# Two products per block for 68 items of the first table, with the halves of a bank added by ScalarE and VectorE

### What does this kernel compute?

```python
def _peer(x, w_q, sub_keys, u_table, v_table):
    ...
        q = (xb @ w_q).reshape(t, PEER_HEADS, 2, PEER_HALF)
        s = jnp.einsum('thpd,hpkd->thpk', q, sub_keys).astype(jnp.float32)
        top_s, top_i = lax.top_k(s, K)
        ...
        best_s, best_pos = lax.top_k(cand_s.reshape(t, PEER_HEADS, K * K), K)
        idx = jnp.take_along_axis(cand_i.reshape(t, PEER_HEADS, K * K), best_pos, axis=-1)
        gate = jax.nn.softmax(best_s, axis=-1).astype(xb.dtype)
        h = jax.nn.gelu(jnp.einsum('thkd,td->thk', u_table[idx], xb), approximate=False)
        return jnp.einsum('thk,thkd->td', gate * h, v_table[idx])
```

### What was edited?

Each of the first 68 items of the first table (WIDE) gets a PSUM bank of its own, one of three in turn. TensorE makes two products per block instead of three: WH against the high and low tokens side by side (448 columns, into both halves of the bank), and WL against the high tokens (224 columns, into the first half). ScalarE copies the second half to SBUF, VectorE adds it to the first half in PSUM, and ScalarE takes Gelu of the sum, one item behind. The sums stand between VectorE's steps of the selection, one per 2000 columns of work (48 in all), then five together after the choice, then one ahead of each of its low halves. Item j on TensorE waits for the Gelu of item j-3. The loops over these items are written out, some small results of the selection lie in PSUM, and the banks of neighbours move.

```diff
+SUM_EVERY = 2000
+WIDE = 4 * HOT_AT
+U_BANKS = (2, 0)
...
+        rest_u = at("rest_u", [P, 2, TD], F32, 4096)
...
+        ti_ps = PS[:, 4, 0:LISTS * TOPK].bitcast(U32).rearrange("p (l k) -> p l k", k=TOPK)
...
+            def hidden(j):
+
+                act.wait_ge(sem("u_sum"), late_at("u_sum", j + 1))
+                A(HS[:, j, :], PS[:, j % 3, 0:TD], ACT.Gelu).then_inc(sem("u_out"), 1)
+
+            def wide_item(j):
+
+                act.wait_ge(w_used, U0 + j + 1)
+                nc.scalar.copy(rest_u[:, j % 2, :], PS[:, j % 3, TD:2 * TD]).then_inc(sem("u_rest"), 1)
+                if j:
+                    hidden(j - 1)
+                split_high_dyn(U0, j // RING * RING + RING + j % RING, j % RING)
...
+            def wide_item(j):
+
+                slot = (U0 + j) % RING
+                if j < 3:
+                    wait("list_out", LISTS - 3 + j)
+                else:
+                    wait("u_out", late_at("u_out", j - 2))
+                pe.wait_ge(w_lo, U0 + j + 1)
+                both = PS[:, j % 3, 0:2 * TD].rearrange("p (a s) -> p a s", a=2)
+                for k in range(KC):
+                    mm(both, WH[:, slot, k * P:(k + 1) * P], XHL[:, :, k, 0:TD], start=(k == 0), stop=False)
+                    last = mm(PS[:, j % 3, 0:TD], WL[:, slot, k * P:(k + 1) * P], XH[:, k, 0:TD], start=False,
+                              stop=(k == KC - 1))
+                last.then_inc(w_used, 1)
...
+            def item_sum():
+
+                j = summed[0]
+                summed[0] += 1
+                wait("u_rest", late_at("u_rest", j + 1))
+                V.tensor_tensor(PS[:, j % 3, 0:TD], PS[:, j % 3, 0:TD], rest_u[:, j % 2, :], ALU.add).then_inc(
+                    sem("u_sum"), 1)
+
+            def behind(columns):
+
+                passed[0] += columns
+                if passed[0] >= SUM_EVERY and summed[0] < 4 * (IJG_AT - 1):
+                    passed[0] -= SUM_EVERY
+                    item_sum()
...
+                link(V.tensor_copy(top_ps, bv[:, t]))
+                last = V.tensor_tensor(be[:, t], top_ps, bv[:, t, :, 0:1].broadcast_to([P, PH, TOPK]), ALU.subtract)
+                behind(512)
...
+            while summed[0] < 4 * IJG_AT + 1:
+                item_sum()
             U0 = FIRST["u"]
             dve.wait_ge(w_lo, U0 + W0)
             for j in range(W0, W1):
+                item_sum()
                 slot = (U0 + j) % RING
                 dve.wait_ge(w_hi, U0 + j + 1)
                 dve.wait_ge(w_used, U0 + j + 1 - RING)
...
-            wait("u_bank_free", 2 * HOT_AT)
+            while summed[0] < WIDE:
+                item_sum()
+            wait("u_out", late_at("u_out", WIDE))
```

More of the change, by code:

```diff
@@ L88 @@
     "ijgT_ready": ("pth_ready", 1),
+    "u_rest": ("kksq_ready", 4),
+    "u_sum": ("yc_ready", 2),
+    "u_out": ("growth_ready", 2),
 }
@@ L330, in bass_blocks @@
         iota_ps = PS[:, 3, S:S + P]
+        ti_ps = PS[:, 4, 0:LISTS * TOPK].bitcast(U32).rearrange("p (l k) -> p l k", k=TOPK)
+        bp_ps = PS[:, 5, 0:PH * TOPK].bitcast(U32).rearrange("p (l k) -> p l k", k=TOPK)
+        bai_ps = PS[:, 6, 0:PH * TOPK].bitcast(U32).rearrange("p (l k) -> p l k", k=TOPK)
+        bbi_ps = PS[:, 6, P:P + PH * TOPK].bitcast(U32).rearrange("p (l k) -> p l k", k=TOPK)
+        top_ps = PS[:, 7, 0:PH * TOPK].rearrange("p (l k) -> p l k", k=TOPK)
         found = PS[:, 4:8, :].rearrange("p b n -> p (b n)")
@@ L994, in u_evac @@
                 act.wait_ge(w_used, U0 + 4 * i + 2 * half + 2)
-                A(HS[:, bass.ds(4 * i + 2 * half, 2), :], PS[:, half, :].rearrange("p (j s) -> p j s", j=2)[:, :, 0:TD],
+                A(HS[:, bass.ds(4 * i + 2 * half, 2), :], PS[:, U_BANKS[half], :].rearrange("p (j s) -> p j s", j=2)[:, :, 0:TD],
                   ACT.Gelu).then_inc(sem("u_bank_free"), 1)
@@ L1043, in split_high_dyn @@
                 nc.scalar.copy(WH[:, slot, :], RAW[:, slot, :]).then_inc(w_hi, 1)
-            with act.Fori(0, IJG_AT - 1) as i:
-                u_body(i)
+            def hidden(j):
[7 more added lines that the diff above has]
+                split_high_dyn(U0, j // RING * RING + RING + j % RING, j % RING)
+            act.wait_ge(sem("x2_stored"), 16)
+            for j in range(4 * (IJG_AT - 1)):
+                wide_item(j)
             act.wait_ge(sem("bv_ready"), late_at("bv_ready", 1))
             A(be[:, :, :, :], be[:, :, :, :], ACT.Exp).then_inc(sem("bexp_ready"), 1)
-            with act.Fori(IJG_AT - 1, IJG_AT) as i:
-                u_body(i)
+            for j in range(4 * (IJG_AT - 1), 4 * IJG_AT):
+                wide_item(j)
             act.wait_ge(sem("ijg_ready"), late_at("ijg_ready", 1))
@@ L1065, in _ @@
                         sem("chosen_landed"), 16)
[L1066 to L1070, removed]
+            nc.scalar.copy(IT[:, :], PS[:, 4, 0:TD])
+            nc.scalar.copy(JT[:, :], PS[:, 4, S:S + TD])
+            nc.scalar.copy(GH[:, :], PS[:, 5, 0:TD]).then_inc(sem("ijgT_ready"), 1)
+            for j in range(4 * IJG_AT, WIDE):
+                wide_item(j)
+            hidden(WIDE - 1)
             u_body(HOT_AT, parks=0)
@@ L1759, in u_body @@
                     if c % 2 == 0:
-                        pe.wait_ge(sem("u_bank_free"), 2 * i + (c // 2 - 1)) if not isinstance(i, int) or i else wait("list_out", LISTS - 3 + c // 2)
+                        if isinstance(i, int) and i == HOT_AT:
+                            wait("u_out", late_at("u_out", WIDE - 2 + c // 2))
+                        else:
+                            pe.wait_ge(sem("u_bank_free"), 2 * i + (c // 2 - 1 - 2 * HOT_AT))
                     pe.wait_ge(w_lo, 4 * i + (U0 + c + 1))
@@ L1767, in u_body @@
                         last = split([(wh, XH[:, k, 0:TD]), (wh, XL[:, k, 0:TD]), (wl, XH[:, k, 0:TD])],
-                                     PS[:, c // 2, (c % 2) * S:(c % 2) * S + TD], k == 0, k == KC - 1)
+                                     PS[:, U_BANKS[c // 2], (c % 2) * S:(c % 2) * S + TD], k == 0, k == KC - 1)
                     last.then_inc(w_used, 1)
[L1770 to L1775, removed]
+            def wide_item(j):
+                slot = (U0 + j) % RING
+                if j < 3:
+                    wait("list_out", LISTS - 3 + j)
+                else:
+                    wait("u_out", late_at("u_out", j - 2))
[6 more added lines that the diff above has]
+                last.then_inc(w_used, 1)
+            wide_item(0)
+            list_scores(LISTS - 1)
+            for j in range(1, 4 * IJG_AT):
+                wide_item(j)
             wait("ijg_ready", late_at("ijg_ready", 1))
@@ L1779, in _ @@
                     k = a * S + t * P
-                    last = tp(PS[:, 2 + a // 2, (a % 2) * S + t * P:(a % 2) * S + (t + 1) * P], ijg[:, t, a, :],
+                    last = tp(PS[:, 4 + a // 2, (a % 2) * S + t * P:(a % 2) * S + (t + 1) * P], ijg[:, t, a, :],
                               ident[:, :])
             last.then_inc(sem("ijg_mm"), 1)
-            with pe.Fori(IJG_AT, HOT_AT) as i:
-                u_body(i)
+            for j in range(4 * IJG_AT, WIDE):
+                wide_item(j)
             u_body(HOT_AT, gates=range(1, 4))
@@ L1805, in _ @@
             item_ready(0, 0)
-            for ch in range(2, KC):
+            for ch in (1, 3, 4, 5, 6, 7):
                 v_chunk(0, ch, start=True)
-            wait("u_bank_free", NK // 2)
-            for ch in range(2):
+            wait("u_bank_free", (NK - WIDE) // 2)
+            for ch in U_BANKS:
                 last = v_chunk(0, ch, start=True)
@@ L2464, in _ @@
             wait("list_out", LISTS)
-            for t in range(NT):
[L2466 to L2481, removed]
+            wait("x2_stored", 16)
@@ new lines, in _ @@
+            summed = [0]
+            passed = [0.0]
+            def item_sum():
[9 more added lines that the diff above has]
+                    item_sum()
@@ new lines, in best @@
+            def best(values, top, index, lists, n):
+                for r in range(2):
+                    for l in range(lists):
+                        behind(n + 64)
+                        ins = V.max(top(l)[:, 8 * r:8 * r + 8], values(l))
+                    link(ins)
+                    for l in range(lists):
+                        behind(n + 128)
+                        ins = V.max_index(index(l)[:, 8 * r:8 * r + 8], top(l)[:, 8 * r:8 * r + 8], values(l))
+                    link(ins)
+                    if r == 0:
+                        for l in range(lists):
+                            behind(n + 128)
+                            ins = V.match_replace(values(l), top(l)[:, 0:8], values(l), -3.0e38)
+                        link(ins)
@@ L2482, in _ @@
+            for t in range(NT):
+                best(lambda l: SC[:, t, l, :], lambda l: tv[:, l, :], lambda l: ti_ps[:, l, :], LISTS, NK)
+                V.tensor_copy(tif[:, :, :], ti_ps)
```

(27 more changed lines are left out.)

### Where does the old version spend its time?

The page is one execution under the profiler, slowest core; times in us unless marked ns, Lnnn a source line. Parts: engine busy times, 40 slices in busy tenths (PEclk is TensorE's granted clock), DMA queues, the critical chain, the costliest instruction groups (busy, mean ns, idle before and its releaser), DMA issues.

```text
span 1373.4 us, 28810 instructions
## 1 busy us (share of the span) xinstructions
PE 1334.6 (97%) x9930; PEld 1213.6 (88%) x9930; DVE 955.4 (70%) x1998; ACT 848.0 (62%) x1463; POOL 840.2 (61%) x410
## 2 busy tenths in 40 slices
PE   8999999999999999989999999999999998999996
PEld 7878888887898767879999998999999998999996
DVE  3784884024664664443999566999988987888885
ACT  5475775436865656556776746888874544555553
POOL 7885899887675522867999748777753222233310
PEclk9999999999999999999999999999999999999998
DMA  5643566655453421654565587565659999898981
GB/s 206 206 136 125 173 199 199 196 186 164 156 169 110 142 75 47 220 186 161 188 203 195 192 317 236 193 203 198 203 197 322 343 345 346 318 320 318 331 292 61
DMA packets 83838, 287.68 MB, mean 209 GB/s; under 512 B 9656, under 2 KB 10040, under 8 KB 83512
## 3 DMA queue, kind: packets, MB, share of 16 engines
q1 hardware_dynamic: 64192, 231.76, 50.6%
q0 software_dynamic: 9216, 33.56, 6.2%
q10 hardware_dynamic: 10360, 21.43, 4.4%
HBM read 277.23 MB, written 9.44 MB: 209 GB/s over the span
## 4 chain that ended last, share of the span: by engine, by line
PE 49%; DMA 7%; DVE 4%; ACT 1%; issue 1%; POOL 0%; ACTq 0%; DVEq 0%; SPq 0%; POOLq 0%
PE PS L1179 25%; PE PS L1802 11%; PE PS L1803 5%; DMA RAW<-weights 5%; PE PS L1742 2%; PE PS L1224 2%; DMA gathered<-u_rows,chosen 1%; DVE WL L2641 1%; PE PS L1225 1%; ACT WH L1084 1%; DMA stage_odd<-gates_rest 1%; DVE XS L2417 0%; DVE gathered L2582 0%; PE PS L1519 0%; DMA x_late<-x 0%
## 5 line engine op out<-in xcount | busy, mean ns | idle before, releaser
L455 POOL TENSOR_TENSOR WL<-RAW,WH 128x1024 fp32r<-128x1024 f32 x294 | 709.2, 2424 | 240.3 <-ACT WH L550 179.1
L1179 PE MATMUL PS<-XHL,WH 128*128 128x224 f32 (+1 forms) x2528 | 434.9, 277 | 4.3 <-POOL WL L455 2.4
L1179 PEld LDWEIGHTS PS<-XHL,WH 128*128 128x128 f32 x2528 | 386.0, 192 | 8.1 <-issue 3.4
L1179 PE MATMUL PS<-XHL,WL 128*128 128x224 f32 (+1 forms) x1264 | 348.6, 276 | 0.0
L1802 PE MATMUL PS<-CHL,WH 128*128 128x448 f32 x1024 | 324.8, 377 | 5.0 <-DVE CHL L2570 5.0
L1803 PE MATMUL PS<-CHL,WL 128*128 128x224 f32 x1024 | 271.4, 265 | 0.0
L550 ACT CAST WH<-RAW 128x1024 fp32r<-128x1024 f32 x184 | 191.2, 1047 | 105.3 <-PE PS L1179 96.4
L1179 PEld LDWEIGHTS PS<-XHL,WL 128*128 128x128 f32 x1264 | 242.5, 192 | 0.0
L1084 ACT CAST WH<-RAW 128x1024 fp32r<-128x1024 f32 x128 | 134.5, 1051 | 157.3 <-PE PS L1803 78.6
L1802 PEld LDWEIGHTS PS<-CHL,WH 128*128 128x128 f32 x1024 | 193.4, 189 | 21.0 <-DVE CHL L2570 5.6
L1803 PEld LDWEIGHTS PS<-CHL,WL 128*128 128x128 f32 x1024 | 196.7, 192 | 0.0
(11 more groups left out here) (433 smaller groups left out, 2121.5 us busy)
## 6 DMA issues: line engine op xcount, KB each, us to landing
RAW<-weights SPq DMA_DIRECT2D x438, 512.0 KB, 3.8
gates_rest<-stage ACTq DMA_DIRECT2D x28, 256.0 KB, 2.2
stage<-gates_rest ACTq DMA_DIRECT2D x7, 512.0 KB, 7.9
stage_odd<-gates_rest ACTq DMA_DIRECT2D x7, 512.0 KB, 9.3
H<-x SPq DMA_DIRECT2D x2, 512.0 KB, 4.5
LG<-rows ACTq DMA_DIRECT2D x2, 512.0 KB, 5.8
LB<-rows ACTq DMA_DIRECT2D x2, 512.0 KB, 8.3
x<-H ACTq DMA_DIRECT2D x1, 1024.0 KB, 5.7
```

Of the source, the lines that this page charges most:

```text
L455: nc.gpsimd.tensor_tensor(WL[:, slot, :], RAW[:, slot, :], plain(WH[:, slot, :]), ALU.subtract).then_inc(w_lo, 1)
L1179: last = mm(dst, a, b, start=start and k == 0, stop=stop and k == len(pairs) - 1)
```

### What were the times without the change?

| | before |
|---|---|
| median of 3 runs | 1373.45 us (1372.4 to 1377.15) |
| span of the profiled execution | 1373.4 us |
| TensorE busy, products | 1334.6 us (97%) |
| VectorE busy | 955.4 us (70%) |
| ScalarE busy | 848.0 us (62%) |
| GpSimd busy | 840.2 us (61%) |
| mean granted TensorE clock | 0.992 |

### What happened to the run time?

Slower: a run takes 2.3% more time than it did.

| | before | after |
|---|---|---|
| median | 1375.24 us (4 runs, 1372.4 to 1377.15) | 1406.55 us (4 runs, 1401.39 to 1409.36) |
| ratio | | 1.0229 (95% interval 1.0211 to 1.0248) |
| span of the profiled execution | 1373.4 us | 1407.4 us |
| TensorE busy, products | 1334.6 us, x9930 | 1341.1 us, x9386 |
| mean granted TensorE clock | 0.992 | 0.976 |

A forecast was written before the change was run, and what follows sets the result against it. VectorE was taken to pace the first 48 items, then a ring through TensorE, ScalarE and VectorE items 54 to 65. About 22 us lost less 4 gained moves the end by 18: 1391 us, range 1381 to 1400.

The forecast's parts named there:

- this ring of waits: Items 54 to 65: sum j-1 needs TensorE's end of j-1, TensorE's item j needs the low half behind that sum; 22 us more.
- twelve items at 4.7 us each for the ring: Items 54 to 65: 2.50 us products, copy and sum 0.87, low half 1.22, some 0.1 at either end: 4.7 us each.
- where 62 were forecast: Items 54 to 67 after the change: 12 x 4.7 + 2 x 2.5 + 0.5 = 62 us, 22 us more than before.
- The gain of the first 48 items: Selection stretch: about 2.6 us an item, paced by VectorE; 3 to 4 us gained up to item 53.
- the 48 sums: VectorE during the selection: the sums of the first 48 items add 48 x 0.40 = 19 us.
- where 13 were forecast: VectorE during the selection: small results moved to PSUM take back perhaps 13 us.
- the 3 to 4 us of the forecast: Up to item 53: the time gained, at about 2.6 us an item paced by VectorE.
- The stretch of before: Items 54 to 67 in the kernel before: about 39.5 us, from about 797 to 836.4 us, partly waiting for transfers.
- What follows: After the changed items: keeps its pace, so the end moves by about 22 - 4 = 18 us.
- The way to the other side: Items 54 to 65: low halves run ahead of the sums, TensorE keeps pair pace; about 1367 us; faster given 0.08.

### Why the prediction had the direction and the mechanism, and missed the size

- **Main cause.** VectorE adds the halves of item j-1 ahead of making the low half of item j. The sum needs TensorE's end of item j-1, and TensorE's item j needs the low half; so TensorE waits in each of twelve items, 4.27 us in the first and 2.08 us in each of the others, 27.2 us in all. With the sums one item later, and all else as in the change, the kernel took 1373.18 us in place of 1406.55; of these waits one of 2.89 us, the first, was left with two others, 7.7 us in all. The forecast named this ring of waits. In the kernel before, with three products and no sums, the same dependency (each of the twelve low halves held until TensorE's end of the item ahead of it) took 1392.17 us against 1373.85, so it costs without pairs and sums too.
- **The step that failed: twelve items at 4.7 us each for the ring.** As a turn at full clock this was nearly right (4.83 measured; its own terms, with 0.1 us at either end, add up to 4.8). But it took TensorE's 2.50 us of products as given, from rows of a stretch in which TensorE never waited, and put the cost of a lower clock at nothing. With the waits the granted clock fell to 0.68 between 793 and 868 us, and the turns took 4.8 to 7.1 us: 6.28 on average (sums of items 53 and 65 at 792.70 and 868.10 us, over 12). Items 54 to 67 and the handing over took 80.5 us (794.51 to 874.98) where 62 were forecast. With the waits filled by unused products the turn stayed at 4.82 us, the clock at 0.98, and the time was 1392.40 us; the clock is the other 14 us of the 1406.55. That 1392.40 lies so close to the 1391 of the forecast is in part luck: in the profiled execution of that kernel the stretch took 67.5 us (790.20 to 857.66), not 62, and 7.1 us came back behind the first gates (529.9 us from there to the end in place of 537.0), where none were forecast. The Trainium skill, "TensorE: Matmul & The Clock Gate", "What's actually happening", says that "the default state is throttled, and activity releases the throttle"; the run with filled waits agrees (0.68 without them, 0.98 with them).
- **The gain of the first 48 items was set too low.** The forecast had VectorE pace them at 2.6 us. They ran at 2.51 (ScalarE's copies of items 3 and 47 start at 662.04 and 772.60 us: 110.56 / 44), the pair pace, since the selection on VectorE grew only from 118.1 to 121.6 us (655.32 to 776.88). The forecast added 19 us for the 48 sums, at the 0.40 us that one takes; but the step behind a sum starts 0.31 us after it (773.34 and 773.65 us), so they cost some 14 to 15 us. The steps whose results moved to PSUM went from 16.3 us to 4.5, with the added copy, so 12 us came back where 13 were forecast. 7.9 us were won by the end of item 47. Waits of 1.71 us, at ScalarE's exponential, and of 4.27 us ahead of item 54 took back most of it, and the forecast had neither of them: item 54 starts 139.2 us after the selection's start (794.51 - 655.32) where it took about 141.8 before. So the 2.6 us that were left there came near the 3 to 4 us of the forecast by two errors that cancel.
- **The stretch of before was read 4 us short.** The forecast let items 54 to 67 and the handing over begin at about 797 us and take 39.5. They took about 43: by ScalarE's cast at 798.77 us in the kernel before, which waited for the end of item 55, item 54 began two items of 2.68 us earlier, at about 793.3. This put the forecast of the loss up, not down: in that stretch it forecast 22 us, and 80.5 - 43.1 = 37 us were lost.
- **What follows does not quite keep its pace.** From the first gates to the end the kernel takes 532.4 us where 537.0 stood. All kernels with later gates show this (529.9 to 531.7 us in three others, one of them with three products per block), so it is no effect of the pairs.
- **The way to the other side.** The prediction named a rival: if the low halves run ahead of the sums, the time is 1367 us. With the sums one item later the kernel took 1373.18 us, the same as before (0.999, 0.9975 to 1.0005): 8 us were won up to item 47 and 10 lost in the last 20 items. In that trace a sum waits 5.93 us for a copy that ScalarE makes only after issuing eight transfers, a low half stands behind steps on the gates, and another behind a gathered row that is 2.52 us late. TensorE's waits in those 20 items are 11.4 us where they were 2.1 before, and the clock there (0.91 from 790 to 829 us) takes some 5 us by an estimate from the trace; fewer products give some 3 back by the same estimate. No run removed one of these alone.

### What carries over to other kernels?

An engine that prepares input for a later item and finishes output of an earlier one, in one program order, must have the preparation run ahead: follow each finishing step back to what it waits for, and if that is the engine being fed, place the step one item later; here that one place was worth 33 us. Where TensorE is made to wait in every item, price the products also at the lower clock: the waits of twelve items cost 19 us with the clock held up and 33 without. Fewer products are worth something only where TensorE sets the pace: with the sums one item later 8 us were won in the first 48 items, and they went again in 20 items that waited for a copy, low halves and a gathered row.

### What did the runs show of the hardware that was not expected?

- Waits shorter than the products of an item can lower the clock. With 2.08 us of wait in each 4.83 us turn, the granted clock fell to 0.68 on average, and turns at full and at half speed stood side by side (1.00 from 801 to 805 us and 0.50 from 825 to 832 us; pairs of products start 0.31 and 0.59 us apart). With 1.39 us of wait in each 4.32 us turn it stayed at 1.00. The length of a wait alone does not tell: with the sums one item later, the item behind a wait of 2.00 us ran at 0.56 (832.50 to 836.40 us) and the one before it, behind a wait of 2.46 us, at 1.00 (827.70 to 830.30 us).
- A cast of 256 columns on VectorE took 2.27 us before and 0.43 us after, with its source moved to PSUM; a subtraction of 128 columns took 1.98 and 0.29. GpSimd subtracts in SBUF all through both selections. In the kernel before, a cast of 128 columns took 2.39 us (from 751.10) beside a subtraction of GpSimd (751.01 to 753.41), and the next cast of the same size, from 753.42, took 0.21. The Trainium skill, "SBUF — State Buffer", "SBUF: two separate sides", says that VectorE, in a 2-port mode or with two inputs in SBUF, and GpSimd share a pair of SBUF ports under an exclusive lock, held for a whole instruction. The two traces agree with that as far as they go; no run moved a result alone.
